# First modulation weights into empty space, the last gated chunk by thirds, and mixers' entries with units in turn

## The diff under test

- The four first modulation groups get 16 KB per partition each in the space of `h_hi` and `h_lo`, one transfer each; x is asked for ahead of them. The second group's matmuls stand ahead of the norm's spreading matmuls.
- The last pass of the feed-forward's loop is written out. In its last gated chunk the second up-product, the eviction, the taps, the gating and the split go by three pieces; the first two down-products take the pieces as they come.
- In the mixers' entries the normalized pieces have twelve buffers in place of four. For even units ScalarE adds the shift in place and GpSimd makes the high part and the remainder (before, ScalarE made the high part, and GpSimd added the shift and made the remainder). In the third piece the two weight units take turns for each kk, where the first unit's whole pass came first.

The unrolled loops, the renumbered semaphore counts and the odd units' unchanged remainder are left out here.

```diff
+        w_first = [at(f"w_first{g}", [P, 4, UNIT], F, o_h + 16384 * g) for g in range(4)]
...
         def mod_fetch(e, g):
             for u in range(4):
-                if not (isinstance(g, int) and g == 0):
+                if g == 4:
+                    e.wait_ge(mod_in[u], 16)
+                else:
                     e.wait_ge(mod_used[u], g)
                 n = 4 * g + u
                 src = ins["wm"][n] if isinstance(n, int) else ins["wm"][bass.ds(n, 1)].rearrange("o p n -> p (o n)")
...
             if g > 0 and not second:
                 e.wait_ge(rows_taken, g // 2)
             for u in range(4):
-                e.wait_ge(mod_in[u], 16 * g + 16)
+                if g < 4:
+                    e.wait_ge(mod_in[g], 16)
+                    w = w_first[g][:, u, :]
+                else:
+                    e.wait_ge(mod_in[u], 16 * g - 32)
+                    w = w_mod[u]
                 for half in range(2):
                     k, q = 2 * u + half, 32 * ((2 * u + half) % 4)
-                    mm = e.matmul(bank[6][q:q + 32, :], mod_weights(k, second), w_mod[u][:, 512 * half:512 * half + 512],
+                    mm = e.matmul(bank[6][q:q + 32, :], mod_weights(k, second), w[:, 512 * half:512 * half + 512],
                                   start=(k < 4 and not second), stop=(k >= 4 and second == 1))
                 mm.then_inc(mod_used[u], 1)
...
+        def piece(c, k):
+            n = 8 * c + k
+            b = n // 4 % NC
+            return ada_all[:, n % 4, b * CW:(b + 1) * CW]
...
-            def part(c, kk, own):
+            def part(c, kk):
                 for q, (w, a) in enumerate(((w_hi, h_hi), (w_lo, h_hi), (w_hi, h_lo))):
                     if q == 0:
-                        e.wait_ge(h_hi_done, 40 * i + 16 + 8 * c + kk + 1)
+                        e.wait_ge((hi_even, h_hi_done)[kk % 2], (12, 28)[kk % 2] * i + (0, 16)[kk % 2] + 4 * c + kk // 2 + 1)
                     elif q == 2:
                         e.wait_ge(h_ready[kk % 2], 20 * i + 8 + 4 * c + kk // 2 + 1)
-                    for w_s in own:
+                    for w_s in (A0, A1):
                         mm = e.matmul(bank[3 * w_s + c][:, 0:CW], w[w_s][:, kk * P:(kk + 1) * P], a[:, kk, chunk(c)],
                                       start=(kk == 0 and q == 0), stop=(kk == KD - 1 and q == 2))
                         if c == 2 and kk == KD - 1 and q == 2:
...
             for c in range(NC):
                 e.wait_ge(tail_out, 6 * i + 2 * c + 2)
-                for own in ((A0,), (A1,)) if c == 2 else ((A0, A1),):
-                    for kk in range(KD):
-                        if c == 0 and kk == 4:
-                            tail_sum(e, i, 2)
-                        part(c, kk, own)
+                for kk in range(KD):
+                    if c == 0 and kk == 4:
+                        tail_sum(e, i, 2)
+                    part(c, kk)
...
-                    nc.scalar.activation(h_hi[:, k, chunk(c)], ada_bufs[k % 4][:, chunk(c)], ACT.Identity,
-                                         bias=mod[:, q_shift + k, 0:1]).then_inc(h_hi_done, 1)
+                    dst, done = (h_hi[:, k, chunk(c)], h_hi_done) if k % 2 else (piece(c, k), h_aff)
+                    nc.scalar.activation(dst, piece(c, k), ACT.Identity, bias=mod[:, q_shift + k, 0:1]).then_inc(done, 1)
...
-                    if k >= 4:
-                        e.wait_ge(h_ready[k % 2], 20 * i + 8 + 4 * c + k // 2 - 1)
+                    if 8 * c + k >= 12:
+                        e.wait_ge(h_ready[k % 2], 20 * i + 8 + (8 * c + k - 12) // 2 + 1)
                     cs = slice(c * CW, min((c + 1) * CW, TP))
-                    e.scalar_tensor_tensor(ada_bufs[k % 4][:, cs], x[:, k, cs], gain[:, k, 0:1], rstd[:, cs],
+                    e.scalar_tensor_tensor(piece(c, k)[:, 0:cs.stop - cs.start], x[:, k, cs], gain[:, k, 0:1], rstd[:, cs],
...
-                else:
-                    for par in range(2):
-                        e.wait_ge(h_ready[par], 20 * i + 18)
-                e.tensor_tensor(as_seq(ada_all[:, :, TP:T]), as_seq(tsam[:, ks, :]),
+                for par in range(2):
+                    e.wait_ge(h_ready[par], 20 * i + 8 + 4 + 2 * half)
+                lo = (half + 2) * CW - TSAM
+                e.tensor_tensor(as_seq(ada_all[:, :, lo:lo + TSAM]), as_seq(tsam[:, ks, :]),
...
             pre(1, range(4, KD))
             lo(1, (5, 7))
+            e.wait_ge(wide_sb, at_sum(i, 2))
+            samples(0)
             pre(2, range(4))
-            samples(0)
-            lo(2, (1, 3))
+            lo(2, (1,))
+            samples(1)
             pre(2, range(4, KD))
-            samples(1)
-            lo(2, (5, 7))
+            lo(2, (3, 5, 7))
         def pool_tail_lo(e, i, q_shift):
             for c in range(NC):
                 for k in range(0, KD, 2):
-                    buf = ada_bufs[k % 4][:, chunk(c)]
-                    e.wait_ge(h_hi_done, 40 * i + 16 + 8 * c + k + 1)
-                    e.tensor_scalar(buf, buf, mod[:, q_shift + k, 0:1], None, ALU.add).then_inc(lo_pre, 1)
-                    e.wait_ge(lo_pre, 12 * i + 4 * c + k // 2 + 1)
-                    e.tensor_tensor(h_lo[:, k, chunk(c)], buf, h_hi[:, k, chunk(c)].bitcast(F),
+                    e.wait_ge(h_aff, AFF_AT[i] + 4 * c + k // 2 + 1)
+                    e.tensor_copy(h_hi[:, k, chunk(c)], piece(c, k)).then_inc(hi_even, 1)
+                    e.wait_ge(hi_even, 12 * i + 4 * c + k // 2 + 1)
+                    e.tensor_tensor(h_lo[:, k, chunk(c)], piece(c, k), h_hi[:, k, chunk(c)].bitcast(F),
                                     ALU.subtract).then_inc(h_ready[0], 1)
...
-            mod_fetch(e, 0)
             for hf in range(4):
                 e.dma_start(x[:, 2 * hf:2 * hf + 2, :], ins["xt"][:, 2 * hf:2 * hf + 2, :]).then_inc(xload[hf], 16)
-            for g in range(1, 4):
-                mod_fetch(e, g)
-                if g == 1:
+            for g in range(4):
+                e.dma_start(w_first[g][:, :, :], ins["wm"][4 * g:4 * g + 4].rearrange("u p n -> p u n")).then_inc(mod_in[g], 16)
+                if g == 0:
                     for s in (A0, A1):
                         fetch(e, "w1", s, s, 0, first=True)
-                    for mm in range(2):
-                        e.dma_start(full[mm][:, FS:FL].rearrange("p (n r) -> p n r", r=FSEG)[:, :, 0:HA],
-                                    ins["hist_a"][mm].rearrange("p (n r) -> p n r", r=HA)).then_inc(hist_in[mm], 16)
+            for mm in range(2):
+                e.dma_start(full[mm][:, FS:FL].rearrange("p (n r) -> p n r", r=FSEG)[:, :, 0:HA],
+                            ins["hist_a"][mm].rearrange("p (n r) -> p n r", r=HA)).then_inc(hist_in[mm], 16)
...
-            z_lo_part(NJ - 1, 1)
+            for c in range(NC):
+                e.wait_ge(ff["zh"], NJ + c)
+                cs = slice(c * CW, (c + 1) * CW if c < 2 else TP)
+                last = e.tensor_tensor(z_lo[1][:, cs], cv[1][:, cs], z_hi[1][:, cs].bitcast(F), ALU.subtract)
+                if c == 2:
+                    last = e.tensor_tensor(z_lo[1][:, TP:T].rearrange("p (n t) -> p n t", t=TS_), cv_sam(cv[1]),
+                                           z_hi[1][:, TP:T].bitcast(F).rearrange("p (n t) -> p n t", t=TS_), ALU.subtract)
+                last.then_inc(ff["zl"], 1)
...
+            def ups_last(j, job):
+                cs = slice(j + NJ, j + NJ + 1)
+                up(j, 0, job, False)
+                e.wait_ge(ff["conv"][1], j)
+                e.wait_ge(ff["zl"], j)
+                segs = u[1][:, 2 + TP:2 + UC].rearrange("p (n r) -> p n r", r=6)
+                nc.scalar.copy(segs[:, :, 0:2], hist[:, cs, :].rearrange("p o (n r) -> p (o n) r", r=2))
+                def out(c):
+                    if c < 2:
+                        e.wait_ge(last_up, 2 * l + c + 1)
+                        nc.scalar.copy(u[1][:, 2 + c * CW:2 + c * CW + CW], bank[3 + c][:, 0:CW]).then_inc(u_last, 1)
+                        e.wait_ge(u_last, 2 * l + c + 1)
+                    else:
+                        e.wait_ge(used[A1], n_split(ph, A1, j))
+                        w_ = TP - 2 * CW
+                        nc.scalar.copy(u[1][:, 2 + 2 * CW:2 + 2 * CW + w_], bank[5][:, 0:w_])
+                        nc.scalar.copy(segs[:, :, 2:6], bank[5][:, w_:CW].rearrange("p (n t) -> p n t", t=TS_)
+                                       ).then_inc(job_free[1], 1)
+                        e.wait_ge(job_free[1], job + 1)
+                    cp = conv_part(c)
+                    nc.scalar.activation(cv[1][:, cp], u[1][:, cp], ACT.Identity, scale=cwb[:, j + NJ, 0:1],
+                                         bias=cwb[:, j + NJ, 3:4]).then_inc(ff["op1"][1], 1)
+                def z_part(c):
+                    e.wait_ge(ff["mul"], j + c + 1)
+                    w_ = CW if c < 2 else TP - 2 * CW
```

(154 more changed lines are left out.)

## The computation

```python
c_act = jax.nn.silu(c)
mod = c_act @ p['w_mod'][l] + p['b_mod'][l]
sh_m, sc_m, g_m, sh_f, sc_f, g_f = jnp.split(mod[:, None, :], N_MOD, axis=-1)
h = _rmsnorm(x, p['norm_mix'][l]) * (1 + sc_m) + sh_m
...
x = x + g_m * out
h = _rmsnorm(x, p['norm_ffn'][l]) * (1 + sc_f) + sh_f
out, nh = _conv_ffn(h, hist_f[l], p['f_wup'][l], p['f_cw'][l], p['f_cb'][l], p['f_wdown'][l])
x = x + g_f * out

def _conv_ffn(h, hist, w_up, cw, cb, w_down):
    u = h @ w_up
    full = jnp.concatenate([hist.astype(u.dtype), u], axis=1)
    y = _dwconv(full, cw) + cb
    g, v = jnp.split(y, 2, axis=-1)
    return (jax.nn.silu(g) * v) @ w_down, full[:, -(CONV_F_WIDTH - 1):]
```

## The kernel as it stood

| what | value |
|---|---|
| time, median of 3 runs | 2638.36 us (2634.05 to 2638.59) |
| the profiled execution: its time, its span | 2634.73 us, 2632.9 us |
| TensorE matmul busy | 2474.8 us (94%) |
| VectorE, ScalarE, GpSimd busy | 1272.8, 945.5, 963.0 us (48%, 36%, 37%) |
| share of TensorE in the chain that ended last | 81% |
| granted TensorE clock, mean | 0.97 |

### Its profile

The page is one execution under the profiler, slowest core; times in us unless marked ns, Lnnn a source line. Parts: engine busy times, 40 slices in busy tenths (PEclk is TensorE's granted clock), DMA queues, the critical chain, the costliest instruction groups (busy, mean ns, idle before and its releaser), DMA issues.

```text
span 2632.9 us, 40178 instructions
## 1 busy us (share of the span) xinstructions
PE 2474.8 (94%) x15995; PEld 2324.3 (88%) x15995; DVE 1272.8 (48%) x1505; ACT 945.5 (36%) x2212; POOL 963.0 (37%) x529
## 2 busy tenths in 40 slices
PE   4899988999999999999899998798999999999996
PEld 2777768989999999999889797688999999999996
DVE  2788885554444443444472214657533343343335
ACT  3311114433434433334363113623433334334344
POOL 1333224464433344344333320145544434334330
PEclk7999999999999999999999999988999999999998
DMA  7467640104444343332311426411111111111101
GB/s 285 153 197 226 201 153 33 56 17 164 164 164 164 134 146 131 124 122 80 110 68 47 154 100 190 159 49 40 65 49 36 38 49 42 48 49 41 49 25 72
DMA packets 91787, 275.98 MB, mean 105 GB/s; under 512 B 27808, under 2 KB 37728, under 8 KB 89824
## 3 DMA queue, kind: packets, MB, share of 16 engines
q1 hardware_dynamic: 91616, 273.42, 30.4%
HBM read 237.25 MB, written 63.00 MB: 114 GB/s over the span
## 4 chain that ended last, share of the span: by engine, by line
PE 81%; DVE 7%; issue 5%; POOL 2%; ACT 2%; DMA 2%; SPq 0%; POOLq 0%; DVEq 0%; ACTq 0%
PE bank L273 51%; PE bank L1823 17%; PE bank L292 2%; PE bank L2049 2%; PE bank L320 1%; POOL w_lo L259 1%; DVE ada_all L711 1%; PE bank L553 1%; PE bank L1851 1%; PE bank L2148 1%; PE bank L415 1%; PE bank L2116 1%; ACT logits L1304 1%; DMA w_raw<-in_ws 1%; PE bank L402 1%
## 5 line engine op out<-in xcount | busy, mean ns | idle before, releaser
L273 PE MATMUL bank<-h_hi,w_hi 128*128 128x352 f32 x2784 | 607.2, 326 | 18.5 <-issue 8.6
L273 PE MATMUL bank<-h_hi,w_lo 128*128 128x352 f32 x2784 | 600.5, 323 | 0.0
L273 PE MATMUL bank<-h_lo,w_hi 128*128 128x352 f32 x2784 | 599.8, 323 | 0.0
L259 POOL TENSOR_TENSOR w_lo<-w_raw,w_hi 128x1024 fp32r<-128x1024 f32 x182 | 487.1, 2678 | 126.7 <-ACT w_hi L1364 113.2
L1464 DVE SCALAR_TENSOR_TENSOR cv<-u,cwb,cv 128x1072 f32<-128x1072 f32 x88 | 150.6, 1712 | 753.5 <-ACT cv L1236 753.5
L273 PEld LDWEIGHTS bank<-h_hi,w_hi 128*128 128x128 f32 x2784 | 473.0, 189 | 45.0 <-issue 31.5
L273 PEld LDWEIGHTS bank<-h_hi,w_lo 128*128 128x128 f32 x2784 | 478.2, 188 | 0.0
L273 PEld LDWEIGHTS bank<-h_lo,w_hi 128*128 128x128 f32 x2784 | 473.2, 188 | 0.0
L255 POOL CAST w_hi<-w_raw 128x1024 fp32r<-128x1024 f32 x168 | 202.4, 1205 | 610.0 <-DMA w_raw<-in_ws 373.8
L510 ACT ACTIVATE tb<-bank,mod 128x352 f32<-128x352 f32 x546 | 258.1, 544 | 236.8 <-PE bank L1823 169.5
L1104 POOL TENSOR_TENSOR z_lo<-cv,z_hi 128x1024 fp32r<-128x1024 f32 x44 | 110.6, 2513 | 472.0 <-ACT z_hi L1254 472.0
(11 more groups left out here) (291 smaller groups left out, 2688.0 us busy)
## 6 DMA issues: line engine op xcount, KB each, us to landing
w_raw<-in_ws SPq DMA_DIRECT2D x182, 512.0 KB, 5.6
w_mod<-in_wm SPq DMA_DIRECT2D x72, 512.0 KB, 6.0
out_kvs<-in_cache SPq DMA_DIRECT2D x8, 4088.0 KB, 20.0
w_modf<-in_wm SPq DMA_DIRECT2D x40, 512.0 KB, 4.1
shifts<-full SPq DMA_DIRECT2D x128, 129.5 KB, 2.5
kb<-in_att SPq DMA_DIRECT2D x18, 512.0 KB, 6.1
w_raw<-in_att SPq DMA_DIRECT2D x18, 512.0 KB, 5.1
x<-in_xt SPq DMA_DIRECT2D x8, 1056.0 KB, 10.4
```

Of the source, the lines that this page charges most:

```text
L259: e.tensor_tensor(w_lo[s][:, :], w_raw[s][:, :], w_hi[s][:, :].bitcast(F), ALU.subtract).then_inc(split[s], 1)
L273: mm = e.matmul(bank[3 * b + c][:, 0:CW], w[s][:, kk * P:(kk + 1) * P], a[:, kk, c * CW:(c + 1) * CW], start=(kk == 0 and q == 0), stop=(k ...
```

## Measured

The edit saved 1.6% of the run time.

The time fell from 2636.98 us to 2594.03 us (medians of four runs), a ratio of 0.9837 with a 95% interval from 0.9821 to 0.9852. The forecast was 2614 us (2605 to 2626): right in direction, with little more than half of the gain.

The account below looks back on a forecast made before the run. The prediction took TensorE (94% busy) to bound the kernel. Savings of 7 us at the start, 12 at the last gated chunks and 5 at the mixers' entries made 24: 2638 - 24 = 2614 us, range 2605 to 2626.

Parts of the forecast that it names:

- only stretches in which TensorE waits can give time back: Whole kernel: TensorE is 94% busy and bounds it, so only its waits can return time; three kinds, 24 us together.
- the 24 us forecast: Whole kernel: 7 us at the start, 12 at the last gated chunks, 5 at the mixers' entries, all on TensorE's path.
- the mechanism and its term: Last gated chunks: by thirds only the last third's chain follows the product, almost wholly covered; after evictions net 12 us less.
- TensorE waits 7.1 us for GpSimd's remainders and 2.3 us for ScalarE: Mixers' entries: these waits shrink with half as many remainders per us and twelve buffers; net 5 us less.
- The cost that was forecast, an eviction behind each entry: Mixers' entries: both output banks finish together again, so TensorE waits for an eviction, 1.7 us twice.
- at 330 GB/s from about 3 us they have landed at 45 to 46 us: Start: x, the first pair of units and all four groups, about 14 MB, asked for without waiting; 7 us less.
- the forecast's own sum: Start: after landing, last group's matmuls up to 4.3 us, then copy, turn and columns 3.2 us, ending near 53 us.
- The way to slower: Mixers' entries: two engines before TensorE stall every piece while the start gives nothing; about 2648 us, slower at 0.02.

## Looking back

### Why the prediction was right in direction and short by 20 us

The main cause of the measured outcome is that at three places of its path TensorE no longer waits for other work or runs at its pace, and no longer at the lower clock that this left behind: at the last gated chunks, now by thirds (19.7 us less when run alone), at the mixers' entries (11.1 us) and at the start (12.3 us); together 43.1 us, and the whole change gave 43.0 us. The forecast had 12, 5 and 7 us. Its premise, that only stretches in which TensorE waits can give time back, is the first step that failed. In the profiled executions TensorE's idle time fell by 24.9 us, near the 24 us forecast, but the same 15995 matmul instructions were also busy for 15.2 us less (2474.8 to 2459.6 us), at a mean granted clock of 0.977 where it had been 0.97. That the idle time meets the sum is partly luck: the traces of the parts alone have 13.1 us less idle time for the chunks, 2.7 for the entries and 5.9 for the start.

**The last gated chunks: the mechanism and its term were right, two terms were missing.** The forecast took two waits of 15.3 us in all, less the evictions that come to stand before the third output: 12 us. The trace after has 0.8 us of these waits and 2.5 us of evictions, and 15.3 - 0.8 - 2.5 = 12.0 us. What was left out: (1) TensorE's clock. In a wait of 7.92 us the granted clock fell, and the 18 matmuls behind it took 4.61 us at a mean clock of 0.63. With idle matmuls in the wait they ran at 1.00, 2.4 GHz, and took 3.30 us; the other layer has 4.60 and 3.30 us, so 1.3 us in each. The Trainium skill, "TensorE: Matmul & The Clock Gate", section "Part 1: The HAM clock gate", says that the gate halves the clock by how busy the array has lately been; the trace agrees, with a granted clock of 0.50 and three matmuls in 0.88 us just behind the wait, and 0.48 us when the clock is back. (2) The loop. Its last pass was written out, and TensorE's idle time put down to "issue" (no releaser in the trace) fell from 8.6 us in eight waits to 6.9 us in six with this part alone: about 1 us in each layer, taken here for a turn of the loop. That makes 12.0 + 2.6 + 1.7 = 16.3 us. The two feed-forwards got 9.0 and 8.9 us shorter in that trace, 17.9 us in all, and the whole kernel 19.7 us (interval 16 to 25); what makes up the rest stays open.

**The entries: the step "TensorE waits 7.1 us for GpSimd's remainders and 2.3 us for ScalarE" failed.** It took the listed waits for the price of the pace. (Less two evictions of 1.7 us they make 6 us; the forecast put 5 without saying why.) In the third piece of the first entry the 48 matmuls took 18.0 us before and 9.3 us after; their busy time at full clock is 7.7 us, so 10.3 us were lost there in one entry, more than the 9.4 us that the list had for both. What set the pace was the chain that makes the remainders, in VectorE, ScalarE and GpSimd through four buffers: TensorE waited there four times for GpSimd, 4.3 us in all, whose shift and remainder took 2.2 to 2.5 us for an even unit, and GpSimd itself stood idle for 2.0 us in the middle until ScalarE had its next high part. TensorE's clock fell meanwhile and its matmuls stretched to 13.1 us, so that the list called this time busy; and the second unit's pass came behind the paced one. The lower clock was not the cause here: idle matmuls held it at 1.00, and the piece still took 17.0 us. Nor was it the order of the units alone: with turns and nothing else the piece took 12.8 us, but the whole kernel gained only 3.7 us by the medians (ratio 0.9990, 0.9980 to 1.0000), since TensorE then waited 1.9 and 1.8 us behind the two entries for GpSimd to split the next unit, and ran slowly behind that. Turns, buffers and GpSimd's lighter work together took the piece to 9.3 us. The buffers were not tried apart from GpSimd's work, so which of these two does more stays open. The cost that was forecast, an eviction behind each entry, is there: 1.4 us twice.

**The start: the step "at 330 GB/s from about 3 us they have landed at 45 to 46 us" failed by size.** The rate was read from windows of 20 us that held the ramp of the first microseconds and gaps. While the queue is full, DMA moves 409 to 413 GB/s in both kernels; before, it moved 2 to 5 GB/s from 30 to 42 us. Afterwards the last of the four groups landed at 39.4 us by the trace's semaphore events, nothing waits for the third and fourth, which run in one stretch from 38.8 us, and the columns are complete at 47.1 us where 53 us had been forecast and 60.0 us was before. With 39.4 us put in, the forecast's own sum (4.3 us of matmuls, 3.2 us for copy, turn and columns) comes to 46.9 us. The Trainium skill, "DMA: Bandwidth & Descriptors", section "Where 436 GB/s comes from", gives about 358 GB/s as one core's half of its HBM stack and 435 GB/s for the ports into SBUF. The 410 GB/s of these windows, with one core running, lie above the first, so that it did not bind here, and under the second. Moving the second group's matmuls ahead of the norm's spread does not explain the gain: alone it brought the columns only 2.3 us sooner and the time to a ratio of 0.9993 (0.9983 to 1.0002), because four buffers still make the fourth group wait for the third to be used. Asking for x first was not tried apart. With it the norm's columns were ready at 30.1 us where they were ready at 35.2 us before, so how much of the 12.3 us is the space's and how much is this order's stays open.

**The way to slower** (even units pass two engines before TensorE may start, about 2648 us) did not come about: in the trace after, TensorE waits in no entry for GpSimd's high parts.

### What to carry to other kernels

A list of waits prices the idle time of an engine and nothing more: price a paced stretch by its length from first to last matmul against the same matmuls at full clock, and look at the granted clock in the stretch behind each long wait. Read a transfer rate from windows in which the queue is full, and look for windows in which it is empty, since those are what a refill without waiting removes. A reordering that moves one wait may only bring the next one forward (the turns alone met the split of the next unit, the moved group met its four buffers), so ask what comes next on the engine that was the pace.

### What the runs showed of the hardware that was not expected

- A wait of TensorE of 7.92 us cost another 1.3 us behind it, by 18 matmuls that took 4.61 us instead of 3.30; one of 7.39 us in the other layer cost as much (4.60 and 3.30 us).
- Idle float32 matmuls of the 128 x 128 identity count as two instructions each: 48 of them, 96 instructions, took 10.63 us, where 7.4 us had been expected.
- In a paced stretch the matmuls stretched at the lower clock (13.14 us busy for 48, 7.68 us at full clock) and hid part of the pace from the list of waits; with the clock held at full by idle matmuls the stretch took 17.0 us, where it took 17.2 and 18.0 us at 0.70 and 0.72.
